# The carry scan of a state space model's halo tiles on GpSimd instead of VectorE

**Profile.** One profiled execution on the slowest core, in us unless ns is written; L12 is line 12 of the kernel. 1 busy time (PEld: TensorE's weight loads), 2 busy tenths in 40 slices (PEclk: granted clock), 3 DMA queues, 4 the chain that ended last, 5 costly groups with the idle time before them and its releaser, 6 DMA issues.

```text
span 8033.2 us, 57688 instructions; the slowest of 8 cores (7974.7 to 8033.2 us)
## 1 busy us (share of the span) xinstructions
PE 3187.4 (40%) x14224; PEld 1364.0 (17%) x14432; DVE 4234.4 (53%) x7361; ACT 1058.0 (13%) x1997; POOL 798.8 (10%) x1030
## 2 busy tenths in 40 slices
PE   4754163353006411287511177620167721147021
PEld 2321021121002100132200033210032310023011
DVE  4246666575882588621488731368832358852010
ACT  1111111111001200111200111110021110011000
POOL 1000010000001011011011111011101101101011
PEclk9876586676558755588855578855568965569555
DMA  3451141240006200077300057400036610026958
GB/s 63 72 93 30 28 80 25 55 74 15 7 4 109 51 8 8 2 117 122 70 9 8 4 89 126 86 16 5 7 58 121 102 34 8 7 38 114 162 106 142
DMA packets 169621, 457.83 MB, mean 57 GB/s; under 512 B 21248, under 2 KB 34560, under 8 KB 165648
## 3 DMA queue, kind: packets, MB, share of 16 engines
q0 software_dynamic: 130112, 366.07, 28.1%
q1 hardware_dynamic: 39184, 88.06, 4.2%
HBM read 794.64 MB, written 45.27 MB: 105 GB/s over the span
## 4 chain that ended last, share of the span: by engine, by line
DVE 44%; PE 25%; DMA 15%; issue 11%; ACT 4%; DVEq 1%; another core or an unknown queue 0%; SPq 0%; ACTq 0%; POOL 0%; POOLq 0%
DVE scr L982 11%; DVE scr L1093 8%; PE ps L631 6%; PE ps L575 5%; DVE scr L773 5%; PE ps L571 5%; DMA wD<-wd 4%; DMA wA<-wu 3%; PE ps L930 3%; DVE rstd_s L652 2%; PE ps L591 2%; DVE scr L1017 2%; DVE scr L1022 2%; DVE scr L804 2%; DVE scr L809 2%
## 5 line engine op out<-in xcount | busy, mean ns | idle before, releaser
L1074 PE MATMUL ps<-scr 128*128 128x512 bf16 x252 | 127.8, 608 | 1950.1 <-DVE scr L982 1744.3
L982 DVE TENSOR_TENSOR scr<-scr,tab_s 128x1024 f32<-128x1024 f32 x512 | 709.9, 1428 | 95.0 <-ACT scr L1009 72.4
L581 DVE TENSOR_TENSOR scr<-scr,ps 128x512 bf16<-128x512 f32 (+1 forms) x308 | 187.7, 612 | 840.9 <-PE ps L575 818.8
L591 PE MATMUL ps<-scr,wD 128*128 128x512 bf16 (+1 forms) x2419 | 510.4, 350 | 295.0 <-DMA wD<-wd 188.8
L571 PE MATMUL ps<-hT_s,wA 128*128 128x512 bf16 (+1 forms) x2424 | 551.1, 360 | 141.9 <-DVE hT_s L552 81.4
L575 PE MATMUL ps<-hT_s,wA 128*128 128x512 bf16 (+1 forms) x2422 | 538.8, 362 | 131.8 <-DVE scr L581 65.4
L930 PE MATMUL ps<-wKV,hT_s 128*32 128x512 bf16 (+1 forms) x1335 | 361.7, 435 | 296.3 <-ACT scr L959 103.7
L982 POOL TENSOR_TENSOR scr<-scr 128x1024 f32<-128x1024 f32 x128 | 303.7, 2397 | 1483.7 <-DVE scr L1093 1483.7
L631 PE MATMUL ps<-hT_s,wA 128*128 128x512 bf16 (+1 forms) x1664 | 406.8, 394 | 109.2 <-DVE hT_s L552 55.6
L1093 DVE TENSOR_TENSOR scr<-scr,apw_s 128x64 f32<-128x64 f32 (+4 forms) x1536 | 317.3, 207 | 132.6 <-DVE scr L1093 7.5
L1074 PEld LDWEIGHTS ps<-scr 128*128 128x128 bf16 x256 | 24.9, 115 | 2041.7 <-issue 2041.7
(11 more groups left out here) (201 smaller groups left out, 4875.8 us busy)
## 6 DMA issues: line engine op xcount, KB each, us to landing
wA<-wg POOLq DMA_DIRECT2D x154, 512.0 KB, 6.5
wA<-wu POOLq DMA_DIRECT2D x154, 512.0 KB, 7.8
wD<-wd POOLq DMA_DIRECT2D x308, 256.0 KB, 4.8
wKV<-w_kv POOLq DMA_DIRECT2D x21, 1024.0 KB, 10.6
wA<-w_u POOLq DMA_DIRECT2D x36, 512.0 KB, 9.8
scr<-bt_scr SPq DMA_DIRECT2D x72, 256.0 KB, 2.7
xT_s<-xT SPq DMA_DIRECT2D x8, 2048.0 KB, 17.2
skv<-c SPq DMA_DIRECT2D x32, 512.0 KB, 38.3
```

The costliest lines, as they stand in the source:

```text
L581: S.op("dve", lambda e, pb=pb, sbi=sbi, hc=hc: e.tensor_tensor(out=hid[:, hc, :Tn], in0=sg[sbi][:, :Tn], in1=ps[:, pb + 1, :Tn], op=ALU.mult),
L591: S.op("pe", lambda e, b=b, j=j, o=o, hc=hc: e.matmul(ps[:, dbase + o, :Tn], lhsT=self.wD[b][:, j, o * 128:(o + 1) * 128], rhs=hid[:, hc, ...
L982: TT = lambda o, a, b, op: (lambda e: e.tensor_tensor(out=o, in0=a, in1=b, op=op))
```

**Timings so far.**

| What | Value |
| --- | --- |
| Time, median of two runs | 8086.37 us (8054.74 to 8118.0) |
| Profiled execution, its own time | 8034.93 us |
| Its span, core 2 | 8033.2 us |
| VectorE, busy | 4234.4 us (53%) |
| TensorE, busy | 3187.4 us (40%) |
| GpSimd, busy | 798.8 us (10%) |
| Halo, 963 to 1499 us: busy TensorE, VectorE, GpSimd | 217.73, 343.94, 26.71 us |
| Halo, 2062 to 2400 us (scan alone): the same | 28.33, 281.21, 0.00 us |

**Computes.**

```python
def step(carry, u_blk):
    hr, hi = carry
    br = jnp.einsum('btgc,gpc->btgp', u_blk, bbar_re)
    bi = jnp.einsum('btgc,gpc->btgp', u_blk, bbar_im)
    pr, pi, sr, si = lax.associative_scan(_scan_op, (ar, ai, br, bi), axis=1)
    xr = pr * hr[:, None] - pi * hi[:, None] + sr
    xi = pr * hi[:, None] + pi * hr[:, None] + si
    ...
    return (xr[:, -1], xi[:, -1]), y
```

**Change tried.** All operations of the carry in the halo tiles go to GpSimd: the copies of the chunk ends out of G, the copies to and from the carried state, and the complex multiply-adds. Order, buffers, shapes and dependencies by name are the same. The tiles of the core's own half keep theirs on VectorE.

```diff
                 for ri in range(2):
                     ge = G[ri].rearrange("p (j c l) -> p j c l", j=2, l=TC)[:, :, :, TC - 1]
-                    V(lambda e, bt=bt, ri=ri, ge=ge: e.tensor_copy(out=zt[ri][:, 2 * bt:2 * bt + 2, 1:NZ], in_=ge), [("hG", ri)], ["h_zt"])
+                    S.op("pool", lambda e, bt=bt, ri=ri, ge=ge: e.tensor_copy(out=zt[ri][:, 2 * bt:2 * bt + 2, 1:NZ], in_=ge), [("hG", ri)], ["h_zt"])
...
-            self.cmul_b(zr[:, :, 1:NZ], zi[:, :, 1:NZ], zt[0][:, :, 1:NZ], zt[1][:, :, 1:NZ], s0, Pa, NZ - 1, zt, "h_zt", "hZ0", add=None)
+            self.cmul_b(zr[:, :, 1:NZ], zi[:, :, 1:NZ], zt[0][:, :, 1:NZ], zt[1][:, :, 1:NZ], s0, Pa, NZ - 1, zt, "h_zt", "hZ0", add=None, eng="pool")
...
                 self.cmul_b(b[0][:, :, st:NZ], b[1][:, :, st:NZ], a[0][:, :, 0:n], a[1][:, :, 0:n], sidx, Pa, n, zt, "hZ%d" % cur, "hZ%d" % (1 - cur),
-                            add=(a[0][:, :, st:NZ], a[1][:, :, st:NZ]), ztg="h_zt")
+                            add=(a[0][:, :, st:NZ], a[1][:, :, st:NZ]), ztg="h_zt", eng="pool")
...
-            V(lambda e, zf=zf, Pa=Pa: e.tensor_copy(out=self.Kc[:, 0, Pa].unsqueeze(2), in_=zf[0][:, :, NZ - 1:NZ]), [ztag], ["Kc"])
+            S.op("pool", lambda e, zf=zf, Pa=Pa: e.tensor_copy(out=self.Kc[:, 0, Pa].unsqueeze(2), in_=zf[0][:, :, NZ - 1:NZ]), [ztag], ["Kc"])
...
-    def cmul_b(self, orr, oi, ar, ai, sidx, Pa, n, zt, tin, tout, add=None, ztg="zt"):
+    def cmul_b(self, orr, oi, ar, ai, sidx, Pa, n, zt, tin, tout, add=None, ztg="zt", eng="dve"):
...
-        S.op("dve", TT(x0, ar, mr, ALU.mult), [tin, "apw"], [ztg])
+        S.op(eng, TT(x0, ar, mr, ALU.mult), [tin, "apw"], [ztg])
...
```

More of the change, by code:

```diff
@@ L817, in ssm_halo_g @@
             zr, zi = Z[0]
-            V(lambda e, Pa=Pa: e.tensor_copy(out=zr[:, :, 0:1], in_=self.Kc[:, 0, Pa].unsqueeze(2)), ["Kc"], ["hZ0"])
-            V(lambda e, Pa=Pa: e.tensor_copy(out=zi[:, :, 0:1], in_=self.Kc[:, 1, Pa].unsqueeze(2)), ["Kc"], ["hZ0"])
-            self.cmul_b(zr[:, :, 1:NZ], zi[:, :, 1:NZ], zt[0][:, :, 1:NZ], zt[1][:, :, 1:NZ], s0, Pa, NZ - 1, zt, "h_zt", "hZ0", add=None)
+            S.op("pool", lambda e, Pa=Pa: e.tensor_copy(out=zr[:, :, 0:1], in_=self.Kc[:, 0, Pa].unsqueeze(2)), ["Kc"], ["hZ0"])
+            S.op("pool", lambda e, Pa=Pa: e.tensor_copy(out=zi[:, :, 0:1], in_=self.Kc[:, 1, Pa].unsqueeze(2)), ["Kc"], ["hZ0"])
+            self.cmul_b(zr[:, :, 1:NZ], zi[:, :, 1:NZ], zt[0][:, :, 1:NZ], zt[1][:, :, 1:NZ], s0, Pa, NZ - 1, zt, "h_zt", "hZ0", add=None, eng="pool")
             cur = 0
@@ L826, in ssm_halo_g @@
                 n = NZ - st
-                V(lambda e, a=a, b=b, st=st: e.tensor_copy(out=b[0][:, :, 0:st], in_=a[0][:, :, 0:st]), ["hZ%d" % cur], ["hZ%d" % (1 - cur)])
-                V(lambda e, a=a, b=b, st=st: e.tensor_copy(out=b[1][:, :, 0:st], in_=a[1][:, :, 0:st]), ["hZ%d" % cur], ["hZ%d" % (1 - cur)])
+                S.op("pool", lambda e, a=a, b=b, st=st: e.tensor_copy(out=b[0][:, :, 0:st], in_=a[0][:, :, 0:st]), ["hZ%d" % cur], ["hZ%d" % (1 - cur)])
+                S.op("pool", lambda e, a=a, b=b, st=st: e.tensor_copy(out=b[1][:, :, 0:st], in_=a[1][:, :, 0:st]), ["hZ%d" % cur], ["hZ%d" % (1 - cur)])
                 self.cmul_b(b[0][:, :, st:NZ], b[1][:, :, st:NZ], a[0][:, :, 0:n], a[1][:, :, 0:n], sidx, Pa, n, zt, "hZ%d" % cur, "hZ%d" % (1 - cur),
-                            add=(a[0][:, :, st:NZ], a[1][:, :, st:NZ]), ztg="h_zt")
+                            add=(a[0][:, :, st:NZ], a[1][:, :, st:NZ]), ztg="h_zt", eng="pool")
                 cur = 1 - cur
@@ L835, in ssm_halo_g @@
             ztag = "hZ%d" % cur
-            V(lambda e, zf=zf, Pa=Pa: e.tensor_copy(out=self.Kc[:, 0, Pa].unsqueeze(2), in_=zf[0][:, :, NZ - 1:NZ]), [ztag], ["Kc"])
-            V(lambda e, zf=zf, Pa=Pa: e.tensor_copy(out=self.Kc[:, 1, Pa].unsqueeze(2), in_=zf[1][:, :, NZ - 1:NZ]), [ztag], ["Kc"])
+            S.op("pool", lambda e, zf=zf, Pa=Pa: e.tensor_copy(out=self.Kc[:, 0, Pa].unsqueeze(2), in_=zf[0][:, :, NZ - 1:NZ]), [ztag], ["Kc"])
+            S.op("pool", lambda e, zf=zf, Pa=Pa: e.tensor_copy(out=self.Kc[:, 1, Pa].unsqueeze(2), in_=zf[1][:, :, NZ - 1:NZ]), [ztag], ["Kc"])
             yield
@@ L1097, in cmul_b @@
         if add is None:
[L1098 to L1103, removed]
-            return
-        S.op("dve", TT(x0, ar, mr, ALU.mult), [tin, "apw"], [ztg])
[L1106 to L1112, removed]
+            S.op(eng, TT(orr, ar, mr, ALU.mult), [tin, "apw"], [tout])
+            S.op(eng, TT(oi, ai, mi, ALU.mult), [tin, "apw"], [tout])
+            S.op(eng, TT(orr, orr, oi, ALU.subtract), [tout], [tout])
+            S.op(eng, TT(oi, ar, mi, ALU.mult), [tin, "apw"], [tout])
+            S.op(eng, TT(ar, ai, mr, ALU.mult), [tin, "apw"], [tin])
+            S.op(eng, TT(oi, oi, ar, ALU.add), [tout, tin], [tout])
+            return
+        S.op(eng, TT(x0, ar, mr, ALU.mult), [tin, "apw"], [ztg])
+        S.op(eng, TT(x1, ai, mi, ALU.mult), [tin, "apw"], [ztg])
+        S.op(eng, TT(x0, x0, x1, ALU.subtract), [ztg], [ztg])
+        S.op(eng, TT(orr, x0, add[0], ALU.add), [ztg, tin], [tout])
+        S.op(eng, TT(x0, ar, mi, ALU.mult), [tin, "apw"], [ztg])
+        S.op(eng, TT(x1, ai, mr, ALU.mult), [tin, "apw"], [ztg])
+        S.op(eng, TT(x0, x0, x1, ALU.add), [ztg], [ztg])
+        S.op(eng, TT(oi, x0, add[1], ALU.add), [ztg, tin], [tout])
     def attention(self, ti, qT, obT, f32, b16):
```

**Effect.** The kernel now needs 5.3% more time.

The changed kernel took 8475.44 us (median of 11 runs, 8456.18 to 8573.36) against 8035.79 us for the kernel before (10 runs): a ratio of 1.0529, interval 1.0493 to 1.0565. That is 5.3% slower; the medians lie 440 us apart. The ratio is estimated over the runs in which neither half of the chip was slowed, so it need not equal the quotient of the medians. The profiled execution has a span of 8456.4 us on core 6, against 8033.2 us before; VectorE's busy time fell from 4234.4 to 3862.1 us, GpSimd's rose from 798.8 to 1572.5 us.

The account below looks back on a forecast made before the run. It took VectorE to bound the halo's scan-alone blocks, 42.4 us each, and expected most of the up to 550 us removed to come back. 8,086 us plus 25 us for late weights gave 8,111 us, predicted as 8,110, range 7,840 to 8,400.

Parts of the forecast that it names:

- The length of the carry on GpSimd: Halo tiles: a dependent operation of up to 64 columns takes 0.4 us on GpSimd, some 24 us for 60.
- A block of the scan alone: Last halo tile: 34 us a block undisturbed, 43 us with some 9 us of mutual delay, no gain over 42.4.
- The delay: Halo blocks: while GpSimd computes, VectorE's same operation takes 2.85 us instead of 1.18; some 9 us of mutual delay a block.
- The late weight loads: Three halo tiles with a feed-forward: weights come late behind 24 us of carry on GpSimd, 1 us a block, some 25 us.
- The slower case it named: Halo carry: 0.6 us a dependent operation adds 12 us a block, 384 us in 32, to 8,470 us; slower by over 2%: 0.31.

**Why the prediction was wrong.**

The main cause of the loss: the copies of the chunk ends, and for a smaller part the carry, were put into GpSimd's in-order queue ahead of the weight loads of the feed-forward steps beside the scan. GpSimd waits there for VectorE's scan, the loads go out after it, and TensorE stands until they land. With those copies alone on GpSimd the kernel was 3.1% slower; the same copies issued three steps later, behind those loads, left it as fast as before (ratio 0.9951). The whole change cost 5.3%; with its copies back on VectorE it cost 1.3%, with its copies only issued later 1.5%. What is left in these two goes with the carry on GpSimd; whether by its wait or by its length stays open.

The forecast was 8,110 us, within 2%, with 7,840 to 8,400 us as the range; it came out at 8475.44 us against 8035.79 us. Step by step:

- **The length of the carry on GpSimd** was put at 24 us for 60 dependent operations of 0.4 us. Undisturbed it ran from 1310.93 to 1333.72 us, 22.8 us or 0.38 us an operation. Right.
- **A block of the scan alone** was put at 43 us, no gain over 42.4 us: the engines delay each other, and VectorE must wait for the copies. Measured 44.6 us, and 43.8 us with the copies on VectorE; VectorE stood 19.4 us for the copies. The size and the wait were right. The delay was only half right: the forecast took from another stage that VectorE's multiplies would slow down from 1.18 to 2.85 us, but they took 1.23 us as before, and it was GpSimd's carry that grew, from 22.8 to 34.3 us.
- **The late weight loads** were put at 1 us a block, some 25 us in all. This is the step that failed. A tile with a feed-forward block beside the scan grew from 541.2 to 690.8 and from 536.0 to 686.5 us, 150 us in eight blocks, 19 us a block; TensorE's waits for weights in the halo rose from 64.5 to 742.3 us. The step counted only the carry's arithmetic ahead of the loads, as if its data were ready. It left out that GpSimd would reach the copies early and wait there for a scan of 12.6 us a half block, twice in every block, with the loads behind it; in the half blocks read GpSimd waited 17.4 to 21.1 us for the first copy's data and 5.1 to 5.4 us for the second's. Those 12.6 us were in the rows it used: 25.2 us a block for two half blocks. The carry too was put too low: with the copies' share taken off, it cost 1.3 to 2.2% of the kernel, an estimate of 4 to 7 us in each of the 24 blocks.
- **The loop that this closes** wasn't seen: loads behind the copies, TensorE's steps behind the loads, the scan's next matmuls behind those steps, the scan behind these, and the copies behind the scan. Over one block of 77.9 us TensorE, VectorE and GpSimd were busy 23.2, 23.6 and 23.0 us, for the most part in turn. Before, TensorE worked on loads issued ahead while VectorE scanned, and waited 1.5 us at most for one of wD.
- **The slower case it named**, 8,470 us, is near the time measured, but by another mechanism: it asked for 0.6 us an operation, and the operations took 0.38 where nothing disturbed them. That the time lies near it is chance.

The relief on VectorE was real: 343.9 us busy in a tile before, 250.5 after. It was worth nothing, because the time that VectorE no longer worked it waited for matmuls that stood behind late weights: 405.5 us in the halo against 52.9 us before, up to 39.5 us at a time.

The Trainium skill, "Perfetto Trace Analysis", section "Tensor Engine Instruction (MATMUL, LD_WEIGHTS)", says that the execution queues of VectorE, ScalarE and GpSimd are strictly first in, first out. The traces agree: loads that stood behind a copy or a carry went out only after it, 0.2 to 0.4 us behind its end in the rows read here. The Trainium skill, "SBUF — State Buffer", section "SBUF: two separate sides", says that a VectorE operation with two inputs in SBUF, the memory on the core, and a GpSimd operation that reads SBUF take a shared port pair exclusively for the whole instruction. The changed kernel agrees in kind: GpSimd's copy of 32 columns took 0.23 us with VectorE idle and 1.23 us beside its multiplies, the length of one multiply. It is not the main cause: where the scan is alone the carry grew by 11.5 us, but the block by 2.2 us only.

**What to carry to other kernels.**

An engine that issues loads is not idle when its busy share is 10%: its place in order is what the loads live on. Before moving work there, ask at each moved operation what it waits for and which loads stand behind it, and price the wait, not the operation. Where the work must go there, issue the next loads first, and put the moved operation where its data will be ready.

**What the runs showed of the hardware.**

Small operations on GpSimd cost little more than on VectorE: with VectorE idle, an operation of up to 64 columns starts 0.38 us after the one before it in the mean of a carry (22.8 us for 60), against 17.2 / 60 = 0.29 us on VectorE. Beside VectorE's two-input multiplies and scans the same operations stretch: in the last halo tile of the changed kernel a carry ran from 2493.52 to 2527.86, 34.3 us instead of 22.8. Its first multiplies took 1.9 us each, against 0.36 us where VectorE was idle, and the copy ahead of them 1.23 us against 0.23 us (timeline of GpSimd in the changed kernel, two places):

```profile
1308.91 0.23 POOL L813 COPY scr<-scr 128x32 f32<-128x32 f32 x1 [5.06 <-DVE scr L809]
...
1311.61 0.72 POOL L1093 TENSOR_TENSOR scr<-scr,apw_s 128x64 f32<-128x64 f32 x2
...
2492.35 1.23 POOL L813 COPY scr<-scr 128x32 f32<-128x32 f32 x1 [5.07 <-DVE scr L809]
...
2496.18 3.75 POOL L1093 TENSOR_TENSOR scr<-scr,apw_s 128x64 f32<-128x64 f32 x2
```
